# First norm of a decoder block: squares, row sums and the reciprocal root laid out anew over ScalarE, VectorE, GpSimd and TensorE

## The chip, the cores and the metric

The kernel runs on all 8 cores of one Trainium2 chip, 4 on each of its two dies. Every core computes its own 64 of the 512 output tokens. The metric is the device time in microseconds of the slowest core. Three runs of the kernel before took 716.8, 717.0 and 717.34 us; the median is 717.0 us.

## The reference

A hybrid decoder block: a SwiGLU feed-forward half step, then two token mixers (a chunked gated linear attention and a sparse attention over chosen keys) that are merged, then a second SwiGLU half step and a last norm. Only its beginning matters here:

```python
def rmsnorm(x, g):
    x32 = x.astype(jnp.float32)
    y = x32 * lax.rsqrt(jnp.mean(x32 * x32, axis=-1, keepdims=True) + EPS)
    return (y * g.astype(jnp.float32)).astype(x.dtype)

def swiglu(x, w_gate, w_up, w_down):
    return (jax.nn.silu(x @ w_gate) * (x @ w_up)) @ w_down

h = h + 0.5 * swiglu(rmsnorm(h, norm_ffn1[l]), ffn1_w_gate[l], ffn1_w_up[l], ffn1_w_down[l])
u = rmsnorm(h, norm_mix[l])
```

D_MODEL is 1024 and the inner width of the feed-forward 2816. Each core carries 528 token columns through this part.

## The kernel before, in words

The hidden state lies transposed: `hT` holds 8 tiles (features in the 128 partitions) of 528 tokens. A product with a weight is made in three fp32r terms, so that little accuracy is lost: a value x is split into a rounded part `xh` and a remainder `xl`, a weight `raw` into `wh` and `wl`, and TensorE adds wh·xh + wh·xl + wl·xh (`chunk_mm`, L752). One weight tile of 1024 columns is one step g of the list `STREAM`: gate 0, up 0, gate 1, up 1 and so on, then the tiles of the down projection. A step over the hidden state is 8 parts k of 6 matmuls of 264 columns, 48 in all; it fills two PSUM banks. The trace view shows two matmuls of one kind as a pair, so a step is 24 pairs and a part k is 3.

The norm is not applied to the input. The gain g is folded into `xh` and `xl`, the products are made from those, and the factor of each token (`rstd`, the reciprocal root of the mean square) is multiplied onto the result when it leaves PSUM (`normed`, L1222). So TensorE can start before the norm is known, but it may write a pair of PSUM banks again only when their last content has been read with `rstd`: there are three pairs for the first steps, so g = 0, 1 and 2 can run without the norm, and g = 3 waits for the evacuation of g = 0 (`s["evac"]`).

Who does what in the first 60 us, by program order of each engine:

- SyncE issues the loads: the first weight, then pairs of tiles of `hT` with the second weight between the first and the second pair, the third weight, then constants.
- ScalarE loads `vecs` (gains) and `ident` (a 128x128 identity) by its own DMA queue, rounds weights (`hi`, L474) and the hidden state (`gained`, L477), squares tiles 4 to 7 (L483), and takes the root (L487). Its functions need tables: Sqrt and Sigmoid each have a table load ahead of their first use.
- GpSimd (POOL) makes the weight remainders (`lo`, L416), all but that of g = 0, and squares tiles 0 to 3 (L425).
- VectorE (DVE) makes `wl` of g = 0 (L1226), the 8 `xl` (L1200), adds the 8 squares into `ssum` (L1209, L1212), and takes the reciprocal of 528 columns (`inv_rms`, L1216).
- TensorE runs 14 matmuls on a constant as a warm-up (L790), then g = 0 and 1 interleaved in halves (k 0 to 3 of both, k 4 to 7 of both), then `norm_sum` (L760), which sums `ssum` over the partitions with the constant matrix `mean` (1/1024) as weights and so leaves the mean squares of all 528 tokens in every partition, then g = 2, 3, ...

```python
elif g == 0:
    for ks in (range(0, 4), range(4, 8)):
        chunk_mm(0, KT, xh, xl, (s["x_lo"], 0), ks)
        chunk_mm(1, KT, xh, xl, None, ks)
    norm_sum(0)
```

After the fourth weight on, loading is by rounds: SyncE loads a weight when the remainder three steps earlier is done (`w_lo`), ScalarE rounds it when TensorE has used the step three earlier (`w_used`), GpSimd makes the remainder. At g = 5 TensorE makes a small product for the position bias (L812), which is a good mark for the end of the first six steps.

## Time and profile before

| | value |
|---|---|
| median of the 3 runs | 717.0 us |
| the profiled execution's own time | 717.7 us |
| its span on its slowest core (core 2) | 715.9 us |
| spans of the 8 cores | 705.0 to 715.9 us |
| TensorE busy on core 2 | 687.1 us (96%) |
| VectorE, ScalarE, GpSimd busy | 40%, 29%, 28% |

The span goes from the first to the last instruction of a core; the time has 1.8 us more around it. Times within the span are read from its start. In the rows, PE is TensorE's matmul, PEld its weight load, DVE is VectorE, ACT ScalarE, POOL GpSimd, SP SyncE. A number in square brackets behind a row is the idle time of the engine ahead of it, with what ended it. PEclk is the granted clock of TensorE as a share of its full 2.4 GHz; 0.50 is its other level, 1.2 GHz.

### The profile page before, as it was taken

How to read it: one execution, taken by the hardware profiler on the slowest of the kernel's cores; microseconds unless marked ns; L12 is line 12 of the kernel's file. 1: busy time of each engine (PE TensorE's matmuls, PEld its weight loads, DVE VectorE, ACT ScalarE, POOL GpSimd, SP SyncE). 2: the span in 40 equal slices, each digit the busy share in tenths (PEclk: the TensorE clock that was granted, in tenths of full speed). 3: DMA queues.
4: the chain of work that ended last, by engine and by line, in shares of the span. 5: the costliest groups of instructions: out<-in, count | busy, mean ns of one | idle time of the engine just before them, and what ended most of it. 6: DMA issues, size and time to landing. Idle time of an engine off the chain costs nothing. (4 is left out here: it accounts for less than half of the span.)

```text
span 715.9 us, 11384 instructions; the slowest of 8 cores (705.0 to 715.9 us)
## 1 busy us (share of the span) xinstructions
PE 687.1 (96%) x5027; PEld 585.2 (82%) x5027; DVE 283.5 (40%) x345; ACT 207.5 (29%) x322; POOL 201.2 (28%) x140
## 2 busy tenths in 40 slices
PE   6799999999999999999999989989999999999976
PEld 6799999899999999999999988824666767753343
DVE  4773353354235433542354866393433000021101
ACT  5332322222222222222222633116644231111010
POOL 3333533542454245434542542010090000000000
PEclk7799999999999999999999999999999999999988
DMA  8135944843552144214321423465991999799992
GB/s 257 53 108 130 224 121 99 268 136 103 160 176 76 45 108 142 60 45 131 120 60 45 133 86 106 164 209 203 317 336 33 321 301 322 265 320 320 336 345 111
DMA packets 24505, 123.44 MB, mean 172 GB/s; under 512 B 2864, under 2 KB 5680, under 8 KB 19976
## 3 DMA queue, kind: packets, MB, share of 16 engines
q1 hardware_dynamic: 23344, 121.14, 52.9%
q10 hardware_dynamic: 1112, 1.57, 0.7%
q8 instruction: 40, 0.66, 0.4%
q14 instruction: 9, 0.07, 0.0%
HBM read 122.42 MB, written 0.28 MB: 171 GB/s over the span
## 5 line engine op out<-in xcount | busy, mean ns | idle before, releaser
L416 POOL TENSOR_TENSOR wl<-raw,wh 128x1024 fp32r<-128x1024 f32 (+2 forms) x96 | 175.4, 1830 | 261.3 <-ACT wh L474 261.3
L752 PE MATMUL pb<-xh,wh 128*128 128x264 f32 x784 | 164.0, 291 | 9.0 <-DVE xl L1200 6.8
L752 PE MATMUL pb<-xl,wh 128*128 128x264 f32 x784 | 162.2, 289 | 0.0
L752 PE MATMUL pb<-xh,wl 128*128 128x264 f32 x784 | 161.7, 288 | 0.0
L474 ACT ACTIVATE wh<-raw 128x1024 fp32r<-128x1024 f32 (+2 forms) x97 | 80.6, 831 | 257.4 <-PE pb L752 233.4
L752 PEld LDWEIGHTS pb<-xh,wh 128*128 128x128 f32 x784 | 124.5, 192 | 11.9 <-issue 5.9
L752 PEld LDWEIGHTS pb<-xl,wh 128*128 128x128 f32 x784 | 124.0, 192 | 0.0
L752 PEld LDWEIGHTS pb<-xh,wl 128*128 128x128 f32 x784 | 123.6, 192 | 0.0
L752 PE MATMUL pb<-ah,wh 128*128 128x264 f32 x352 | 71.9, 285 | 0.0
L752 PE MATMUL pb<-ah,wl 128*128 128x264 f32 x352 | 71.6, 285 | 0.0
L752 PE MATMUL pb<-al,wh 128*128 128x264 f32 x352 | 71.6, 285 | 0.0
L1261 DVE SCALAR_TENSOR_TENSOR hT<-pb,hT 128x528 f32<-128x528 f32 x48 | 33.6, 706 | 71.7 <-PE pb L752 71.7
L752 PEld LDWEIGHTS pb<-ah,wh 128*128 128x128 f32 x352 | 54.8, 188 | 0.2
L752 PEld LDWEIGHTS pb<-al,wh 128*128 128x128 f32 x352 | 54.6, 188 | 0.0
L752 PEld LDWEIGHTS pb<-ah,wl 128*128 128x128 f32 x352 | 54.5, 188 | 0.0
L1240 DVE TENSOR_TENSOR g<-zg,sg 128x528 f32<-128x528 f32 x22 | 42.1, 1916 | 19.6 <-ACT sg L524 19.6
L1010 PE MATMUL pb<-pT,utok 128*128 128x256 f32 x192 | 44.7, 379 | 0.0
L1249 DVE TENSOR_TENSOR al<-actf,ah 128x528 fp32r<-128x528 f32 x22 | 35.7, 1622 | 19.3 <-ACT ah L528 19.3
L1222 DVE TENSOR_TENSOR zg<-pb,rstd 128x528 f32<-128x528 f32 x22 | 15.6, 707 | 61.2 <-PE pb L752 61.1
L1010 PEld LDWEIGHTS pb<-pT,utok 128*128 128x128 f32 x192 | 34.8, 190 | 4.2
L774 PE MATMUL pb<-ring,u 128*64 128x512 f32 (+1 forms) x176 | 34.2, 540 | 2.4 <-DMA ring<-in_w_own 2.4
L991 PE MATMUL pb<-u,qkT 128*128 128x264 f32 x128 | 29.6, 388 | 0.0
(253 smaller groups left out, 623.9 us busy)
## 6 DMA issues: line engine op xcount, KB each, us to landing
ring<-in_w_own SPq DMA_DIRECT2D x19, 2048.0 KB, 13.5
raw<-in_w_up SPq DMA_DIRECT2D x44, 512.0 KB, 4.0
ring<-in_w_own SPq DMA_DIRECT2D x20, 512.0 KB, 5.5
raw<-in_w_down SPq DMA_DIRECT2D x32, 256.0 KB, 2.7
late_gla<-in_w_own SPq DMA_DIRECT2D x3, 2048.0 KB, 16.1
late_bias<-in_w_own SPq DMA_DIRECT2D x3, 2048.0 KB, 18.6
late_rows<-in_w_own SPq DMA_DIRECT2D x3, 2048.0 KB, 18.0
ring<-in_w_own SPq DMA_DIRECT2D x4, 1536.0 KB, 22.8
```

The lines of the kernel that those rows point to most:

```text
L416: pool.tensor_tensor(wl[:, g % SPLIT, 0:cols], raw[:, g % RAW, 0:cols], f(wh[:, g % SPLIT, 0:cols]), ALU.subtract).then_inc(s["w_lo"], 1)
L474: act.activation(wh[:, g % SPLIT, 0:cols], raw[:, g % RAW, 0:cols], ACT.Copy).then_inc(s["w_hi"], 1)
L752: mm = pe.matmul(pb[:, b + i, 0:HALF], w, x[:, k, i * HALF:(i + 1) * HALF], start=k == 0 and n == 0, stop=k == kts - 1 and n == 2)
L774: mm = pe.matmul(pb[g * OWN:(g + 1) * OWN, bank, 0:n], x(k0 + k), ring_at(name)[:, c:c + n], start=k0 + k == 0, stop=k0 + k == KT - 1)
L991: mm = pe.matmul(pb[:, 2 * (t % 2) + i, 0:HALF], qkT[:, k, t * P:(t + 1) * P], u[:, k, i * HALF:(i + 1) * HALF], start=k == 0, stop=k == K ...
L1010: mm = pe.matmul(out(pb[:, bank, 0:PART]), utok[0:n, c - 1, m * P:(m + 1) * P], rows(pT[0:n, c - 1, :]), start=False, stop=c == len(CHUNKS ...
L1222: dve.tensor_tensor(two(dst), wide(PAIR[g]), two(rstd[:, :]), ALU.mult).then_inc(s["evac"], 1)
L1240: dve.tensor_tensor(g2[:, :], zg[:, :], sg[:, :], ALU.mult).then_inc(s["gated"], 1)
L1249: dve.tensor_tensor(al[:, k, :], actf[:, :], f(ah[:, k, :]), ALU.subtract).then_inc(s["act_lo"], 1)
L1261: dve.scalar_tensor_tensor(out=two(hT[:, m, :]), in0=wide(PAIR[g]), scalar=0.5, in1=two(hT[:, m, :]), op0=ALU.mult, op1=ALU.add).then_inc( ...
```

## The change

The first norm is computed in another way, over "few numbers". All 8 squares of it are made by ScalarE, each into a buffer of its own (`first_sq`, the first of them `ssum` itself), so 7 additions on VectorE are left, and the copy L1209 goes. GpSimd does nothing until those additions are through; `wl` of g = 1 and 2 are made by VectorE. TensorE then sums with the roles exchanged: 6 matmuls whose weights are 88 token columns of `ssum` and whose moving operand is one column of `mean`. That leaves each token's mean square once, as an 88x6 block. Root (ScalarE) and reciprocal (VectorE) work on that block. A second set of 6 matmuls spreads it: the weights are one column of the block broadcast to 128 columns, the moving operand is an 88x88 part of the identity; the result, every token's factor in every partition, is copied from PSUM to `rstd` by ScalarE. Both sets stand inside step g = 2, behind its parts k 0 to 1 and k 2 to 4. The Sigmoid table is loaded between the root and that copy. The warm-up has 30 matmuls in place of 14. `ident` is loaded by SyncE behind the third weight, and the second weight is loaded behind the second pair of `hT` tiles; ScalarE rounds it behind `xh` of tile 3 in place of tile 1. The second norm, before the mixers, is kept as it was.

```diff
-WARMUP = 14
-CONSTS = 4
+WARMUP = 30
+CONSTS = 5
+SPAN, SPANS = 88, NT // 88
...
+        first_sq = [ssum, *sq, zg, sg, g2, actf, rstd]
...
                 sp.dma_start(hT[:, 2 * n:2 * n + 2, :], io["xT"][:, 2 * n:2 * n + 2, :]).then_inc(h_in[n], 16)
-                if n == 0:
+                if n == 1:
                     stream(1)
...
-            for t, name in ((admit, "admit"), (stack, "stack"), (masks, "lvlmask"), (wlr, "w_lr")):
+            for t, name in ((ident, "ident"), (admit, "admit"), (stack, "stack"), (masks, "lvlmask"), (wlr, "w_lr")):
...
             pool.memset(mean[:, :], 1.0 / D).then_inc(s["ones_ok"], 1)
-            pool.wait_ge(s["w_lo"], 1)
-            lo(1)
-            for m in range(KT // 2):
-                if m % 2 == 0:
-                    pool.wait_ge(h_in[m // 2], 16)
-                pool.tensor_tensor(sq_of(0, m)[:, :], hT[:, m, :], hT[:, m, :], ALU.mult).then_inc(s["squared_p"], 1)
-            for g in range(2, G_END):
+            pool.wait_ge(s["w_lo"], SPLIT)
+            pool.wait_ge(s["ss_acc"], KT - 1)
+            for g in range(SPLIT, G_END):
...
-            act.dma_start(vecs[:, :], io["vecs"]).then_inc(s["consts"], 16)
-            act.dma_start(ident[:, :], io["ident"]).then_inc(s["consts"], 16)
+            act.dma_start(vecs[:, :], io["vecs"]).then_inc(s["vecs_in"], 16)
...
+            def first_square(m):
+                act.activation(first_sq[m][:, :], hT[:, m, :], ACT.Square).then_inc(s["squared"], 1)
...
                 gained(m, V_FFN1)
-                if m == 1:
+                if m == 3:
                     hi(1)
-            for m in range(KT // 2, KT):
-                square(0, m)
-                if m == KT // 2:
-                    hi(2)
+                elif m in (5, 7):
+                    first_square(m // 2 - 2)
+            first_square(2)
+            hi(2)
+            for m in range(3, KT):
+                first_square(m)
             hi(SPLIT)
             act.wait_ge(s["eps_ok"], 1)
             act.activation(rms2[:, :], eps[:, :], ACT.Sqrt)
             act.wait_ge(s["ss_sum"], 1)
-            root(two(sq[0][:, :]), wide(4), s["rms_ok"])
+            act.activation(rms_few, pb[0:SPAN, 4, 0:SPANS], ACT.Sqrt, bias=eps[0:SPAN, :]).then_inc(s["rms_ok"], 1)
+            act.activation(frms[:, :], eps[:, :], ACT.Sigmoid)
+            act.wait_ge(s["spread"], 1)
+            act.activation(two(rstd[:, :]), wide(4), ACT.Copy).then_inc(s["rstd_ok"], 1)
...
+            def few_sums():
+                pe.wait_ge(s["ss_acc"], KT - 1)
+                for i in range(SPANS):
+                    mm = pe.matmul(pb[0:SPAN, 4, i:i + 1], ssum[:, i * SPAN:(i + 1) * SPAN], mean[:, 0:1], start=True, stop=True)
+                mm.then_inc(s["ss_sum"], 1)
+
+            def spread_few():
+                pe.wait_ge(s["consts2"], 16 * CONSTS)
+                pe.wait_ge(s["few_ok"], 1)
+                for i in range(SPANS):
+                    o = i % 3 * SPAN
+                    mm = pe.matmul(pb[:, 4 + i // 3, o:o + SPAN], rstd_few[:, i:i + 1].to_broadcast([SPAN, P]),
+                                   ident[0:SPAN, 0:SPAN], start=True, stop=True)
+                mm.then_inc(s["spread"], 1)
...
-                    norm_sum(0)
+                elif g == 2:
+                    chunk_mm(2, KT, xh, xl, None, range(0, 2))
+                    few_sums()
+                    chunk_mm(2, KT, xh, xl, None, range(2, 5))
+                    spread_few()
+                    chunk_mm(2, KT, xh, xl, None, range(5, KT))
...
+            lo(0)
+            dve.wait_ge(s["vecs_in"], 16)
             for m in range(KT):
                 x_low(m, V_FFN1, 0)
-            for m in range(KT):
-                add_square(0, m)
-            inv_rms(0)
+                if m == 3:
+                    lo(1)
+            for m in range(1, KT):
+                if m == 4:
+                    lo(2)
+                first_add(m)
+            dve.wait_ge(s["rms_ok"], 1)
+            dve.reciprocal(rstd_few, rms_few).then_inc(s["few_ok"], 1)
+            dve.wait_ge(s["rstd_ok"], 1)
```

On TensorE, at the end of steps 0 and 1, the program of before has one group of two matmuls for the norm, ahead of step 2:

```order
L752 MATMUL pb<-xh,wl 128x264 x2
L752 MATMUL pb<-xh,wh 128x264 x2
L752 MATMUL pb<-xl,wh 128x264 x2
L752 MATMUL pb<-xh,wl 128x264 x2
L760 MATMUL pb<-ssum,mean 128x264 x2
L752 MATMUL pb<-xh,wh 128x264 x2
L752 MATMUL pb<-xl,wh 128x264 x2
L752 MATMUL pb<-xh,wl 128x264 x2
```

The changed program has, inside step 2 (from the last pair of its part k = 1 on), the sums (L761), three parts k of step 2, and the spreading (L769; `few_64` is the block of reciprocals):

```order
L753 MATMUL pb<-xh,wl 128x264 x2
L761 MATMUL pb<-mean,ssum 88x1 x6
L753 MATMUL pb<-xh,wh 128x264 x2
L753 MATMUL pb<-xl,wh 128x264 x2
L753 MATMUL pb<-xh,wl 128x264 x2
L753 MATMUL pb<-xh,wh 128x264 x2
L753 MATMUL pb<-xl,wh 128x264 x2
L753 MATMUL pb<-xh,wl 128x264 x2
L753 MATMUL pb<-xh,wh 128x264 x2
L753 MATMUL pb<-xl,wh 128x264 x2
L753 MATMUL pb<-xh,wl 128x264 x2
L769 MATMUL pb<-ident,few_64 128x88 x6
```

The wait for the sum of squares has moved 6 pairs down TensorE's program, and a second wait, for the reciprocals, stands 9 pairs behind it.

On VectorE, from the remainders of the hidden state to the reciprocal, before:

```order
L1200 SCALAR_TENSOR_TENSOR xl<-hT,vecs,xh 128x528 x8
L1209 COPY ssum<-sq_88 128x528
L1212 TENSOR_TENSOR ssum<-ssum,sq_89 128x528
L1212 TENSOR_TENSOR ssum<-ssum,zg 128x528
L1212 TENSOR_TENSOR ssum<-ssum,sg 128x528
L1212 TENSOR_TENSOR ssum<-ssum,g_85 128x528
L1212 TENSOR_TENSOR ssum<-ssum,actf 128x528
L1212 TENSOR_TENSOR ssum<-ssum,sq_88 128x528
L1212 TENSOR_TENSOR ssum<-ssum,sq_89 128x528
L1216 RECIPROCAL rstd<-sq_88 128x528
```

The same stretch of VectorE in the changed program:

```order
L1221 SCALAR_TENSOR_TENSOR xl<-hT,vecs,xh 128x528 x4
L1247 TENSOR_TENSOR wl<-raw,wh 128x1024
L1221 SCALAR_TENSOR_TENSOR xl<-hT,vecs,xh 128x528 x4
L1228 TENSOR_TENSOR ssum<-ssum,sq_88 128x528
L1228 TENSOR_TENSOR ssum<-ssum,sq_89 128x528
L1228 TENSOR_TENSOR ssum<-ssum,zg 128x528
L1247 TENSOR_TENSOR wl<-raw,wh 128x1024
L1228 TENSOR_TENSOR ssum<-ssum,sg 128x528
L1228 TENSOR_TENSOR ssum<-ssum,g_85 128x528
L1228 TENSOR_TENSOR ssum<-ssum,actf 128x528
L1228 TENSOR_TENSOR ssum<-ssum,rstd 128x528
L1260 RECIPROCAL few_64<-few_63 88x6
```

Two weight remainders (L1247) have come in, the copy has gone, and the reciprocal has 6 columns in place of 528.

## Rows read from the trace of the kernel before

**Rows 1.** Waits of TensorE over the whole span: waited for, total, times, longest.
```profile
PE pb L752 <- DVE xl L1200: 6.8, 3, 3.9
PE pb L760 <- DVE ssum L1212: 4.2, 1, 4.2
```
**Rows 2.** Timeline of TensorE on core 2: start us, us, what, count.
```profile
1.00 5.63 PE L790 MATMUL pb<-mean 128*128 128x128 f32 x28 [1.00 <-POOL mean L419]
10.58 0.78 PE L752 MATMUL pb<-xh,wh 128*128 128x264 f32 x2 [3.95 <-DVE xl L1200]
...
19.70 0.41 PE L752 MATMUL pb<-xh,wh 128*128 128x264 f32 x2
...
26.80 0.41 PE L752 MATMUL pb<-xh,wl 128*128 128x264 f32 x2
31.36 2.13 PE L760 MATMUL pb<-ssum,mean 128*128 128x264 f32 x4 [4.15 <-DVE ssum L1212]
...
58.27 1.02 PE L812 MATMUL pb<-oneh,relb 32*8 32x512 f32 x2
```
**Rows 3.** Stretches of core 2: length, busy PE PEld DVE ACT POOL; PEclk, DMA.
```profile
10.00:15.00 5.00, 3.63 (x15) 3.36 (x16) 3.86 (x4) 3.36 (x6) 3.65 (x2) 0.50 1.00 320
30.00:35.00 5.00, 3.65 (x12) 3.24 (x13) 1.94 (x3) 1.46 (x2) 0.00 (x0) 0.50 0.00 0
40.00:45.00 5.00, 5.00 (x43) 5.00 (x43) 4.22 (x4) 1.79 (x3) 4.27 (x2) 1.00 0.53 175
```
**Rows 4.** Timeline of VectorE on core 2.
```profile
5.89 1.23 DVE L1226 TENSOR_TENSOR wl<-raw,wh 128x1024 fp32r<-128x1024 f32 x1 [5.02 <-ACT wh L474]
9.66 1.45 DVE L1200 SCALAR_TENSOR_TENSOR xl<-hT,vecs,xh 128x528 fp32r<-128x528 f32 x2 [2.55 <-ACT xh L477]
12.25 10.82 DVE L1200 SCALAR_TENSOR_TENSOR xl<-hT,vecs,xh 128x528 fp32r<-128x528 f32 x6 [1.14 <-ACT xh L477]
...
29.78 1.52 DVE L1212 TENSOR_TENSOR ssum<-ssum,sq 128x528 f32<-128x528 f32 x2
34.26 3.45 DVE L1216 RECIPROCAL rstd<-sq 128x528 f32<-128x528 f32 x1 [2.95 <-ACT sq L487]
```
**Rows 5.** Timeline of GpSimd on core 2, first weight remainder.
```profile
11.35 2.38 POOL L416 TENSOR_TENSOR wl<-raw,wh 128x1024 fp32r<-128x1024 f32 x1 [10.40 <-ACT wh L474]
```
**Rows 6.** Timeline of ScalarE on core 2.
```profile
8.81 1.36 ACT L477 ACTIVATE xh<-hT,vecs 128x528 fp32r<-128x528 f32 x2 [2.95 <-DMA ident<-in_ident]
...
14.20 2.71 ACT L477 ACTIVATE xh<-hT,vecs 128x528 fp32r<-128x528 f32 x4 [1.35 <-DMA hT<-in_xT]
16.82 0.63 ACT L483 ACTIVATE g<-hT 128x528 f32<-128x528 f32 x1
...
33.52 0.70 ACT L487 ACTIVATE sq<-pb,eps 128x528 f32<-128x528 f32 x1 [6.15 <-PE pb L760]
34.24 1.28 ACT L524 ACT_TABLE_LOAD   x1
```
**Rows 7.** DMA issues between 1.1 and 2.3 us, core 2: KB, us to landing.
```profile
hT<-in_xT SPq DMA_DIRECT2D x1, 528.0 KB, 7.4
...
raw<-in_w_up SPq DMA_DIRECT2D x1, 512.0 KB, 8.5
```
**Rows 8.** Forms of fp32 matmuls: ns min/median/max, first and last start.
```profile
L790 PEld LDWEIGHTS pb<-mean x28: 192/333/333, 1.0 to 6.2; 128*128 128x128 f32 x28
L1161 PE MATMUL pb<-mean,h2s x32: 167/197/197, 646.4 to 647.3; 128*64 128x1 f32 x32
L1189 PEld LDWEIGHTS pb<-fsq,stack x4: 206/216/224, 710.6 to 711.8; 128*128 128x128 f32 x4
```
**Rows 9.** The chain that ended last, fp32 transposes of 128x128: start, us, records.
```profile
486.57 0.59 PE pb L766 x4
```
**Rows 10.** Timeline of VectorE on core 6, first remainders.
```profile
11.74 1.45 DVE L1200 SCALAR_TENSOR_TENSOR xl<-hT,vecs,xh 128x528 fp32r<-128x528 f32 x2 [3.09 <-ACT xh L477]
```
**Rows 11.** The chain that ended last, its end on core 2: start, us.
```profile
668.92 35.09 DMA ring<-in_w_own
```

More of the change, by code:

```diff
@@ L174, in build @@
         blast = put("blast", [P, GH])
-        nmax = put("nmax", [P, TILES])
-        rowsum = put("rowsum", [P, TILES])
+        few = [put(f"few{i}", [P, 8]) for i in range(2)]
+        rms_few, rstd_few = (x[0:SPAN, 0:SPANS] for x in few)
+        nmax, rowsum = (x[:, 0:TILES] for x in few)
         rinv = put("rinv", [P, TILES])
@@ L320, in ring_at @@
             return late[s_][:, :] if s_ in late else ring[:, s_, :]
-        names = """consts consts2 biases w_hi w_lo w_used evac x_hi x_lo squared squared_p ss_acc ss_sum rms_ok
-            rstd_ok eps_ok lvl_cast ones_ok anew zh_ok wz_ok mz_ok ukeep_ok um_ok prm_ok ul_ok prm_in pl_ok gnorm_in
+        names = """vecs_in consts2 biases w_hi w_lo w_used evac x_hi x_lo squared ss_acc ss_sum rms_ok
+            few_ok spread rstd_ok eps_ok lvl_cast ones_ok anew zh_ok wz_ok mz_ok ukeep_ok um_ok prm_ok ul_ok prm_in pl_ok gnorm_in
             sig gated gated2 act_hi act_lo line_mm line_ok line_st strip_in uown_g uown_ok u_ok hown_ok iw_mm iw_ok
@@ L478, in gained, with square @@
                    .then_inc(s["x_hi"], 1)
-            def square(n, m):
-                if n or m >= 6:
-                    act.wait_ge(s["ss_acc"], n * KT + m - 1 if n else m - 5)
-                act.activation(sq_of(n, m)[:, :], hT[:, m, :], ACT.Square).then_inc(s["squared"], 1)
+            def first_square(m):
+                act.activation(first_sq[m][:, :], hT[:, m, :], ACT.Square).then_inc(s["squared"], 1)
+            def square(m):
+                act.wait_ge(s["ss_acc"], KT - 1 + max(0, m - 1))
+                act.activation(sq[m % 2][:, :], hT[:, m, :], ACT.Square).then_inc(s["squared"], 1)
             def root(out, mean_square, then):
@@ L489, in _ @@
             hi(0)
-            act.wait_ge(s["consts"], 32)
+            act.wait_ge(s["vecs_in"], 16)
             for m in range(KT):
@@ L532, in _ @@
                     gained(m, V_MIX)
-                    square(1, m)
+                    square(m)
             act.wait_ge(s["act_lo"], FT)
@@ L1201, in x_low, with first_add, add_square @@
                                          op0=ALU.mult, op1=ALU.subtract).then_inc(s["x_lo"], 1)
-            def add_square(n, m):
-                if n == 0 and m < KT // 2:
-                    dve.wait_ge(s["squared_p"], m + 1)
-                else:
-                    dve.wait_ge(s["squared"], KT // 2 * n + m + 1 if n else m - KT // 2 + 1)
-                if m == 0:
-                    dve.tensor_copy(ssum[:, :], sq_of(n, 0)[:, :]).then_inc(s["ss_acc"], 1)
-                else:
-                    dve.wait_ge(s["ss_acc"], KT * n + m)
-                    dve.tensor_tensor(ssum[:, :], ssum[:, :], sq_of(n, m)[:, :], ALU.add).then_inc(s["ss_acc"], 1)
-            def inv_rms(n):
-                dve.wait_ge(s["rms_ok"], n + 1)
-                dve.reciprocal(rstd[:, :], sq[0][:, :]).then_inc(s["rstd_ok"], 1)
-                dve.wait_ge(s["rstd_ok"], n + 1)
+            def first_add(m):
+                dve.wait_ge(s["squared"], m + 1)
+                if m > 1:
+                    dve.wait_ge(s["ss_acc"], m - 1)
+                dve.tensor_tensor(ssum[:, :], ssum[:, :], first_sq[m][:, :], ALU.add).then_inc(s["ss_acc"], 1)
+            def add_square(m):
+                dve.wait_ge(s["squared"], KT + m + 1)
+                if m == 0:
+                    dve.tensor_copy(ssum[:, :], sq[0][:, :]).then_inc(s["ss_acc"], 1)
+                else:
+                    dve.wait_ge(s["ss_acc"], KT - 1 + m)
+                    dve.tensor_tensor(ssum[:, :], ssum[:, :], sq[m % 2][:, :], ALU.add).then_inc(s["ss_acc"], 1)
             def normed(dst, g):
@@ L1271, in _ @@
                               ALU.mult).then_inc(s["uown_g"], 1)
-            inv_rms(1)
+            dve.wait_ge(s["rms_ok"], 2)
+            dve.reciprocal(rstd[:, :], sq[0][:, :]).then_inc(s["rstd_ok"], 1)
+            dve.wait_ge(s["rstd_ok"], 2)
             dve.wait_ge(s["uown_g"], 1)
```

18 lines of the change are left out of this document (8 added, 10 removed).

## The prediction

> **What bounds the kernel now.** The first view is the busy time: TensorE works 687.1 of 715.9 us, so what TensorE loses is what can be won. The second is its waits [rows 1]: the two largest of the whole span belong to this prelude, `xl` before the first steps and the sum of squares before the second step. The third is its timeline [rows 2]. Warm-up until 6.63, then idle until `xl` of tile 0 comes at 10.58; steps 0 and 1 until about 27.1; idle 4.15 us until 31.36; the norm sum; then steps 2 to 5 until the bias product at 58.27. The fourth is the granted clock [rows 3]: it is 0.50, that is 1.2 GHz, in 10 to 15 us and again in 30 to 35, behind the two idle stretches, and 1.00 from 40 on. From row 19.70 on (full level) 29 more pairs begin until 26.80, so a pair takes (26.80 - 19.70) / 29 = 0.245 us, a part k 0.735, a step 5.88. In 40 to 45 us PE is busy for all 5.00 us, and no wait is shown until 58.2, so steps 3 to 5 took 17.6 us and step 3 began at 58.27 - 17.6 - 0.1 = 40.6. That is the mark against which I count. Ideally three steps take 17.6 us; from the first matmul at 10.58 to 40.6 they took 30.
>
> Why the sum is late stands in the other timelines. An `xl` takes 0.73 us while GpSimd is idle (1.45 for 2) and 10.82 / 6 = 1.80 once GpSimd works at 11.35 [rows 4, 5]. The eight additions follow, 0.76 each when undisturbed (1.52 for 2), the last ending at 31.30. The reciprocal over 528 columns then costs 3.45 more, under the cover of step 2.
>
> **The change, part by part (core 2, the slowest).**
>
> Start of data. ScalarE began `xh` at 8.81, put down to `ident` [rows 6]; the first `hT` pair had landed at 1.17 + 7.4 = 8.6 [rows 7]. So taking `ident` off saves 0.2 us at the head. The second weight landed at 1.64 + 8.5 = 10.1; the second pair of `hT` now has that place. `xh` of tiles 0 and 1 run 8.6 to 10.0, `xl` of them end at 10.1 and 10.9, tiles 2 and 3 at 11.9 and 12.6. The weight rounding behind tile 3 ends at 12.8, its remainder on VectorE (1.23 us, as in rows 4) at 14.1.
>
> Warm-up. The weight load of the warm-up reads 333 ns at the median and 192 at the least [rows 8]; its first matmuls ran at the low level although PEclk shows 1.00 there, its last at the high one. The 16 added matmuls are 32 records. At the high level a 128-column fp32 record costs what the transposes show, 0.59 / 4 = 0.147 us [rows 9]: 32 x 0.147 = 4.7, end 6.63 + 4.7 = 11.3. At the pace of the whole old warm-up, 5.63 / 28 = 0.20, it would be 6.4 and the end 13.0. I take 11.3. That is later than the first `xl` (10.1), so TensorE starts 0.7 us later than before, but without the idle stretch, and at the high level.
>
> Steps 0 and 1. k 0 at 11.3, k 1 at 12.0, k 2 at 12.8, k 3 until 14.2. The four parts of step 1 start at 14.2 (its remainder is ready at 14.1) and end at 17.2; the last four of step 0 need `xl` 5 to 8. The third `hT` pair came at 14.2 [rows 6]: `xh` 4 and 5 until 15.5, one square (0.63), `xh` 6 and 7 until 17.4, last `xl` 18.2. TensorE asks for it at 19.4. So step 0 ends at 20.1 and step 1 at 23.0, against 27.1: 4.1 us won, all of it by clock and by the missing idle time.
>
> Sum of squares. ScalarE's squares are 2 to 3 us ahead of the additions. VectorE: additions 1 to 3 until 20.9 (0.81 from start to start), the remainder of step 2 until 22.2, four additions until 25.4. Before it was 31.3. Two parts of step 2 run until 24.5, so TensorE idles 0.9 us; both falls of the level before stood behind idle stretches of about 4 us [rows 2, 3], so I count none here.
>
> Six sums: 12 records with 88 weight columns and one moving column. No row shows this. From below, 32 records with 64 columns began within 0.9 us, 646.4 to 647.3 [rows 8], 0.03 each, together 0.4. From above, a 128-column load with one moving column took 0.216, together 2.6. I take 0.10 each, 1.2, between the 64-column case and the transposes' 0.147 for 128. The Trainium skill, "TensorE: Matmul & The Clock Gate", section "LDWEIGHTS (loading the stationary operand)", has the load take columns / 1.2 in ns, 73 for 88 columns; 12 of those are 0.9, an estimate by that page, and the mark would come 0.3 us earlier. By that rule 64 columns take 53 ns, and the trace shows less than that from start to start.
>
> Sums end 26.6. Root, reciprocal: the fixed cost of tiny instructions, about 0.8 us with handovers, ready at 27.4. The three parts k 2 to 4 cover it until 28.8. Then the spreading, 12 records of 128 weight columns: at 0.147 it is 1.8, end 30.6; from below 12 x 0.07 (88 moving columns against the transposes' 128 with the load hidden), 0.9; from above 2.6. The Sigmoid table (1.28 us, [rows 6]) is loaded from 27.2 and hidden. The copy to `rstd` takes 0.70 like the root of the same shape, until 31.4; VectorE evacuates step 0 until 32.2. k 5 to 7 run until 32.8, so step 3 begins at 32.8, with 0.6 us to spare. If that cover is gone, each us of delay in this chain is a us.
>
> Off the path: the reciprocal over 528 columns (3.45) goes, but it was covered by step 2. GpSimd starts its first remainder, step 3's, at 25.4 and has it at 27.8, 5 us early; step 4's can only be rounded behind the first Sigmoid, at about 33.8, its remainder ends at 36.5 against a need at 38.7. The fifth weight load behind `rstd_ok` is issued 6 us earlier than at 37.7. The second norm is unchanged.
>
> **The sum.** Step 3 at 32.8 instead of 40.6: 7.8 us. On core 6 the first `xl` stood 2.1 us later than on core 2 [rows 4, 10]. There TensorE would start with `xl` at about 12.3, only 1.0 us behind core 2, and the later sum of squares takes little of that back; I estimate 8.8 us of gain, so the cores with late data gain more and core 2 stays the slowest. What follows is bound by TensorE until 440 us and its loads are released by TensorE's progress, so the gain is carried to the end one for one: 717.7 - 7.8 = 709.9. This execution is 0.7 us above the median of the runs shown, so the median after is forecast at 709.2.
>
> **Rivals.** First, the small matmuls and the warm-up cost their upper ends: 1.4 + 0.8 us for sums and spreading, and up to 1.7 for the warm-up, less about 0.9 that the wait for the sum takes back. The chain through the reciprocals then has no slack. The gain is 4.8, the time 712.2. For it speaks that the only 128-column load next to a one-column operand took 0.216. Against it, the 64-column case.
>
> Second, they cost their lower ends, 0.8 + 0.9 less; the gain is 9.5 and the time 707.5. Then the evacuation of step 0 becomes the late one and keeps up to 0.5 us back: 708.
>
> Third, the end absorbs it. The chain ends with a weight load that took 35.09 us to land [rows 11]; the last stretch is close to DMA-bound by that row. If those transfers stood in a line that began independent of the prelude, half the gain would go: 713. Against it: that load was issued only at 668.92, when TensorE freed its buffer, so it moves with TensorE.
>
> Fourth, the change does not do what it says: VectorE is slow for another reason than GpSimd. Then the last `xl` comes at 23 and the sum at 30; TensorE idles 5 us and the level falls again. Only the first idle stretch is won, 2 us: 715. Against it: 0.73 and 1.80 in one timeline, with GpSimd's first instruction between them [rows 4, 5].
>
> Fifth, slower than before: the spreading's weights are one column read 128 times, and no row shows such a read. If it costs a bank or address conflict for each column, all of it is TensorE's own time. It turns the gain into a loss from (1.8 + 7.8) / 12 = 0.80 us a record. At 1.0 us the 12 records take 12, 10.2 more than counted, and the time is 719.4.
>
> **How the numbers follow.** Forecast 0.60 (its own range 708 to 711.5), first rival 0.16, second 0.12, third 0.06, fourth 0.03, fifth 0.03. The range 706.5 to 712.6 holds the forecast, the second and most of the first. A measurement of this kernel can tell 0.2%, 1.4 us, from no change: faster by more 0.94 (the fourth case is on the edge), within it 0.03, slower 0.03.
>
> **What would show it.** Right: PEclk 1.00 from the first step on, no 0.50 in 30 to 35; `xl` at 0.73 to 0.76 throughout; the last addition at about 25.4; step 3 at about 32.8 and the bias product at 50.5 on core 2. Each small group's length shows between its neighbours' starts. Wrong: an idle stretch before the six sums of more than 2 us, one before step 3 (the evacuation late), or a difference at the bias product that is not there at the end of the span.

## The result, and the profile after

The kernel after takes 709.3 us where the kernel before, on the same chip, takes 717.2. Its runs that enter the comparison took 708.61, 709.27 and 710.01 us; a fourth, of 777.47 us, ran with one die at a granted clock of 0.82 to 0.86 and is left out, as such disturbed runs are left out of every time below that stands beside a ratio. The ratio is 0.989, with a 95% interval of 0.987 to 0.991, so the kernel is faster by 1.1%. The forecast was 709.2 us, within 706.5 to 712.6.

The profiled execution took 709.27 us. A small table shows how each core's span divides at one landmark, the first instruction of the bias product (58.27 us on core 2 in [rows 2]), below called the mark:

| | before | after |
|---|---|---|
| mark, mean of 8 cores | 58.8 us | 49.8 us |
| mark on core 2, on core 6 | 58.3, 60.8 us | 49.4, 51.2 us |
| from the mark to the end, mean of 8 cores | 651.9 us | 653.3 us |
| span of core 2, of core 6 | 715.9, 714.0 us | 701.2, 707.5 us |
| span, mean of 8 cores | 710.7 us | 703.1 us |
| slowest core | 2 | 6 |

The head of the page of after, for its slowest core: busy time of the engines, and TensorE's granted clock in 40 slices.

```profile
PE 681.8 (96%) x5079; PEld 583.6 (82%) x5079; DVE 272.2 (38%) x346; ACT 209.6 (30%) x328; POOL 190.8 (27%) x134
PEclk9999999999999999999999999999999999999998
```

TensorE's timeline on core 2, after: start, length, what, count, and in brackets the idle time ahead with what ended it. It answers to [rows 2].

```profile
0.99 9.38 PE L806 MATMUL pb<-mean 128*128 128x128 f32 x60 [0.99 <-POOL mean L418]
10.60 0.48 PE L753 MATMUL pb<-xh,wh 128*128 128x264 f32 x2 [0.22 <-DVE xl L1221]
...
23.86 0.40 PE L753 MATMUL pb<-xh,wl 128*128 128x264 f32 x2
24.94 1.10 PE L761 MATMUL pb<-mean,ssum 128*88 128x1 f32 x12 [0.67 <-DVE ssum L1228]
25.90 0.49 PE L753 MATMUL pb<-xh,wh 128*128 128x264 f32 x2
...
28.17 1.47 PE L769 MATMUL pb<-ident,few 88*128 88x88 f32 x12
29.43 0.49 PE L753 MATMUL pb<-xh,wh 128*128 128x264 f32 x2
...
49.42 1.02 PE L833 MATMUL pb<-oneh,relb 32*8 32x512 f32 x2
```

Two idle stretches of about 4 us have become 0.22 and 0.67 us on core 2; on the other cores the one ahead of step 0 is 0 to 2.50 us long. The length of a small group is read from its start to its neighbour's, since the lengths shown overlap: the sums take 25.90 - 24.94 = 0.96 us, the spreading 29.43 - 28.17 = 1.26 us. The stretches of core 2 say the same of the clock (columns as in [rows 3]; the share behind the counts is the granted clock):

```profile
10.00:15.00 5.00, 4.77 (x38) 4.40 (x37) 3.71 (x5) 3.21 (x6) 0.00 (x0) 1.00 1.00 286
...
30.00:35.00 5.00, 5.00 (x43) 5.00 (x42) 3.19 (x5) 2.54 (x5) 2.26 (x1) 1.00 0.56 159
```

Both stretches stood at 0.50 before [rows 3]. Seven cores have 1.00 from 10 to 45 us. Core 6, which had idled 1.93 us ahead of step 0, has 0.73 in 10 to 15 and 0.93 in 15 to 20 us. VectorE's timeline on core 2, after, answers to [rows 4]:

```profile
9.69 2.81 DVE L1221 SCALAR_TENSOR_TENSOR xl<-hT,vecs,xh 128x528 fp32r<-128x528 f32 x4 [2.90 <-ACT xh L471]
...
24.17 0.71 DVE L1228 TENSOR_TENSOR ssum<-ssum,rstd 128x528 f32<-128x528 f32 x1
26.37 0.19 DVE L1260 RECIPROCAL few<-few 88x6 f32<-88x6 f32 x1 [1.49 <-ACT few L503]
30.32 0.71 DVE L1241 TENSOR_TENSOR zg<-pb,rstd 128x528 f32<-128x528 f32 x1 [3.77 <-ACT rstd L506]
```

An `xl` takes 2.81 / 4 = 0.70 us; six of them had taken 10.82. The last addition ends at 24.88 instead of 31.30, and the reciprocal costs 0.19 us instead of 3.45. ScalarE's timeline on core 2, after [rows 6]:

```profile
8.84 2.67 ACT L471 ACTIVATE xh<-hT,vecs 128x528 fp32r<-128x528 f32 x4 [3.31 <-DMA hT<-in_xT]
...
26.07 0.26 ACT L503 ACTIVATE few<-pb,eps 88x6 f32<-88x6 f32 x1 [1.53 <-PE pb L761]
26.35 1.28 ACT L504 ACT_TABLE_LOAD   x1
...
29.68 0.61 ACT L506 ACTIVATE rstd<-pb 128x528 f32<-128x528 f32 x1 [1.83 <-PE pb L769]
```

The first row is now ended by `hT` and not by `ident`. The table load lies in the gap between root and copy, where it costs nothing.

### The profile page after: what moved, and what is told of

Its sections match the earlier page's. It is cut to its first block and busy times, and to the rows that moved or that the text cites. A ratio compares the mean times of both kernels' runs of the same rounds, so it can differ in the third digit from the quotient of the medians.

```text
span 707.5 us, 11489 instructions; the slowest of 8 cores (698.7 to 707.5 us)
## 1 busy us (share of the span) xinstructions
PE 681.8 (96%) x5079; PEld 583.6 (82%) x5079; DVE 272.2 (38%) x346; ACT 209.6 (30%) x328; POOL 190.8 (27%) x134
## 5 line engine op out<-in xcount | busy, mean ns | idle before, releaser
L415 POOL TENSOR_TENSOR wl<-raw,wh 128x1024 fp32r<-128x1024 f32 (+2 forms) x94 | 170.9, 1822 | 263.1 <-ACT wh L468 237.8
L753 PE MATMUL pb<-xh,wh 128*128 128x264 f32 x784 | 161.5, 287 | 5.2 <-DVE xl L1221 4.0
L753 PEld LDWEIGHTS pb<-xh,wh 128*128 128x128 f32 x784 | 122.5, 189 | 7.2 <-issue 3.1
L753 PEld LDWEIGHTS pb<-xl,wh 128*128 128x128 f32 x784 | 122.2, 189 | 0.0
L790 PE MATMUL pb<-ring,u 128*64 128x512 f32 (+1 forms) x176 | 32.5, 519 | 2.2 <-DMA ring<-in_w_own 2.2
```

The lines of the kernel that those rows point to most:

```text
L415: pool.tensor_tensor(wl[:, g % SPLIT, 0:cols], raw[:, g % RAW, 0:cols], f(wh[:, g % SPLIT, 0:cols]), ALU.subtract).then_inc(s["w_lo"], 1)
L753: mm = pe.matmul(pb[:, b + i, 0:HALF], w, x[:, k, i * HALF:(i + 1) * HALF], start=k == 0 and n == 0, stop=k == kts - 1 and n == 2)
L790: mm = pe.matmul(pb[g * OWN:(g + 1) * OWN, bank, 0:n], x(k0 + k), ring_at(name)[:, c:c + n], start=k0 + k == 0, stop=k0 + k == KT - 1)
```

## The experiments

Twelve runs were made on three further chips (e5 and e6 repeat after and before, e8 repeats e2; on the first and third chip after itself was not run). Each time is set against the kernel before on the same chip, which took 727.7 us on the first (e1 to e4), 764.6 on the second (e5 to e8) and 722.7 on the third (e9 to e12). On the second chip two cores of one die had a granted clock of about 0.86 in every run of every kernel, so its times are compared only with one another, and there is no ratio for them. The main measure is the mark, mean of the 8 cores: 58.8 and 59.0 in two profiles of before, 49.8 and 49.9 in two of after. The arrival of the first data moves it: the first `xl` started at 8.4 to 12.0 us, from core to core and from run to run. So a single core's mark is compared only together with it, and means agree to some tenths.

### e1: the changed kernel with the short warm-up

```diff
-WARMUP = 30
+WARMUP = 14
```

> The changed kernel with 14 warm-up matmuls instead of 30. Theory (the warm-up buys the high level of the clock for steps 0 and 1, the rest of the gain comes from the sum of squares): the warm-up ends at 6.6 us, the first step starts at about 10.4 on core 2 at the low level and stays there for some 5 to 9 us; steps 0 and 1 end 3 to 4 us later than the 23.4 us of the changed kernel, the wait of 0.7 to 1 us ahead of the six sums goes, so the bias product on core 2 comes 2.5 to 3 us later, at about 52.2 instead of 49.4, and the time is about 712. Rival (the sum of squares alone sets step 3, warm-up worth nothing): bias product within 0.5 us of 49.4, time 709.6.

Measured: mark 50.8 us, 720.2 us, ratio 0.990 (0.987 to 0.994). Two views of core 7, where the data came late (first `xl` at 10.70): TensorE's timeline, and two stretches.

```profile
0.99 6.13 PE L806 MATMUL pb<-mean 128*128 128x128 f32 x28 [0.99 <-POOL mean L418]
11.62 0.78 PE L753 MATMUL pb<-xh,wh 128*128 128x264 f32 x2 [4.49 <-DVE xl L1221]
```

```profile
10.00:15.00 5.00, 3.38 (x15) 3.41 (x16) 4.03 (x5) 3.71 (x6) 0.00 (x0) 0.52 1.01 306
15.00:20.00 5.00, 5.00 (x36) 5.00 (x35) 3.99 (x6) 5.00 (x9) 0.00 (x0) 0.80 1.00 339
```

This core idled 4.49 us, worked at the low level and had its mark at 54.3 (48.8 in after). Core 2 had its first `xl` at 8.89, idled 2.83 us, had a clock of 0.67 in 10 to 15 us and 1.00 behind it, and its mark was 48.9, no later than after's 49.4. So the long warm-up pays where the data come late. In the mean over the cores it is worth about 1 us, clearly less than the 2.5 to 3 expected.

### e2 and e8: the full-width norm at the new place

The sum keeps `mean` as weights, root and reciprocal run over 528 columns, and the spreading and the copy are gone; the place inside step 2 stays. e8 repeats e2 beside after (e5) on one chip.

```diff
-                for i in range(SPANS):
-                    mm = pe.matmul(pb[0:SPAN, 4, i:i + 1], ssum[:, i * SPAN:(i + 1) * SPAN], mean[:, 0:1], start=True, stop=True)
+                for i in range(2):
+                    mm = pe.matmul(pb[:, 4 + i, 0:HALF], mean[:, :], ssum[:, i * HALF:(i + 1) * HALF], start=True, stop=True)
...
-            dve.reciprocal(rstd_few, rms_few).then_inc(s["few_ok"], 1)
+            dve.reciprocal(rstd[:, :], sq[0][:, :]).then_inc(s["rstd_ok"], 1)
```

> The changed kernel, but with the old norm arithmetic at the new place inside step 2: two matmuls of 264 columns with the constant matrix as weights, root and reciprocal over 528 columns, no spreading. Theory (the few numbers save nothing on TensorE's path, as step 2 covers the long reciprocal): sums 1.0 us instead of 1.0, no spreading (1.26 us less on TensorE), but the reciprocal ends at about 30.4 and the evacuation of step 0 at 31.1 on core 2; step 3 starts at about 31.2 against 31.65: bias product 0.3 to 0.6 us earlier, time 709.2, same within what can be measured. Rival (the chain of root and reciprocal is on the path, as the change's few numbers suppose): step 3 starts 2 us or more later than 31.65, bias product at 51.5 or later, time 712.

> The changed kernel with the full-width norm inside step 2 (two sums over 264 columns, root and reciprocal over 528, no spreading), beside the changed kernel on one chip. Its first profile had the bias product at 49.2 as a mean of the cores and a ratio of 0.9825. Theory (the long reciprocal is covered by step 2, the spreading is not free): bias product 0.5 to 1.0 us earlier than the changed kernel's in this job and the time 0.3 to 1.0 us less. Rival (the few numbers pay): later, and the time more by 0.5 or more.

Measured: e2 has the mark at 49.2 us and 714.4 us, ratio 0.983 (0.978 to 0.987). e8 has the mark at 49.6, where e5 has 49.9, and a time of 755.75 where e5 has 755.55. VectorE's timeline of e2 on core 2, and TensorE's wait there:

```profile
25.73 3.45 DVE L1252 RECIPROCAL rstd<-sq 128x528 f32<-128x528 f32 x1 [2.10 <-ACT sq L483]
29.21 0.71 DVE L1233 TENSOR_TENSOR zg<-pb,rstd 128x528 f32<-128x528 f32 x1
```

```profile
PE pb L751 <- DVE zg L1233: 0.6, 1, 0.6
```

The long reciprocal costs TensorE 0.4 to 0.6 us of waiting, on seven of the 8 cores. In exchange it does without the 1.26 us of spreading. (Step 3 of after begins at 31.71 us on core 2; the 31.65 in the expectation is 0.06 too low.) So the part that gives the change its name, the few numbers, wins nothing that these runs can tell; the gain has to lie in the other parts, the place of the sum among them, which e2 keeps.

### e3: GpSimd squares the first four tiles again

```diff
+            for m in range(KT // 2):
+                if m % 2 == 0:
+                    pool.wait_ge(h_in[m // 2], 16)
+                pool.tensor_tensor(first_sq[m][:, :], hT[:, m, :], hT[:, m, :], ALU.mult).then_inc(s["ones_ok"], 1)
```

> The changed kernel, but GpSimd squares tiles 0 to 3 again while VectorE makes the remainders; ScalarE squares only 4 to 7. Theory (GpSimd at work is what slows VectorE's instructions with two SBUF inputs): the xl of tiles 0 to 3 take about 1.5 to 1.8 us each instead of 0.70, so they end at about 15.5 instead of 12.5 on core 2, the remainder of step 1 at 17, the last addition at about 27; TensorE idles 3 us in steps 0 and 1 and 0 to 1 ahead of the sums; bias product 2.5 to 3.5 us later than 49.4, time about 712.5. Rival (VectorE was slow for another reason): xl stay at 0.70, nothing moves, time 709.6, or less as ScalarE has four squares fewer.

Measured: mark 51.2 us, 717.6 us, ratio 0.987 (0.983 to 0.991). VectorE's and GpSimd's timelines on core 2:

```profile
8.75 5.24 DVE L1222 SCALAR_TENSOR_TENSOR xl<-hT,vecs,xh 128x528 fp32r<-128x528 f32 x4 [2.15 <-ACT xh L475]
```

```profile
7.88 1.07 POOL L422 TENSOR_TENSOR ssum<-hT 128x528 f32<-128x528 f32 x1 [6.94 <-DMA hT<-in_xT]
8.91 3.03 POOL L422 TENSOR_TENSOR sq<-hT 128x528 f32<-128x528 f32 x2
11.90 1.53 POOL L422 TENSOR_TENSOR zg<-hT 128x528 f32<-128x528 f32 x1
```

Four `xl` take 5.24 us, 1.31 each against 0.70, and GpSimd works beside nearly all of that. One square takes it 1.07 us with VectorE idle for most of it, and 1.5 beside VectorE, so both lose. TensorE waits for `xl` on every core, 1.3 to 3.2 us in 3 or 4 pieces. The cause is the expected one; the size is smaller, 1.3 us of mean mark where 2.5 to 3.5 were expected. With it came a relief for ScalarE, which has four squares fewer: the last addition ends at 24.3 on core 2, 0.6 before after's. And the data came 0.6 us earlier here than in after (first `xl` at 9.6 against 10.2 in the mean). So 1.3 is a lower bound for what an idle GpSimd gives.

It is also a bound for the squares alone, as e3 leaves the weight remainders of steps 1 and 2 on VectorE. The trace of before shows that the remainders cost VectorE more. Its six late `xl` on core 2 started at 12.25, 14.21, 15.70, 17.19, 18.68 and 20.17 us: the four beside squares took 1.49 from start to start, the last one, beside a remainder, took 2.90. One of the additions met the next remainder:

```profile
25.96 2.90 DVE L1212 TENSOR_TENSOR ssum<-ssum,g 128x528 f32<-128x528 f32 x1
25.93 2.37 POOL L416 TENSOR_TENSOR wl<-raw,wh 128x1024 fp32r<-128x1024 f32 x1 [3.43 <-ACT wh L474]
```

The additions ahead of it and behind it take 0.71. So this one remainder of GpSimd made the sum of squares 2.2 us late, and it did so on all 8 cores (2.90 to 2.92 us). No run put the remainders back alone.

### e4: the kernel before with the long warm-up

```diff
-WARMUP = 14
+WARMUP = 30
```

> The kernel before with 30 warm-up matmuls and nothing else changed. Theory (in the kernel before, the sum of squares at 31.3 us sets the start of step 2, so a faster start is lost in the wait): steps 0 and 1 end about 3 us earlier, the idle time ahead of the norm sum grows from 4.2 to about 7 us, the level of the clock falls all the same; bias product on core 2 within 0.5 us of 58.3, time 717. Rival (the warm-up is worth its clock gain by itself): bias product 3 us earlier, time 714.

Measured: mark 59.0 us, 726.2 us, ratio 0.999 (0.996 to 1.001). TensorE's waits and two stretches on core 2:

```profile
PE pb L752 <- DVE xl L1200: 6.5, 4, 2.1
PE pb L760 <- DVE ssum L1212: 4.3, 1, 4.3
```

```profile
15.00:20.00 5.00, 3.07 (x15) 2.86 (x16) 5.00 (x4) 4.48 (x7) 5.00 (x4) 0.73 1.00 329
...
35.00:40.00 5.00, 5.00 (x33) 5.00 (x33) 4.16 (x2) 2.02 (x3) 0.00 (x0) 0.72 0.01 3
```

TensorE starts at the high level and is starved at once: `xl` comes each 1.8 us, it waits three times up to 18 us (1.77, 2.12 and 0.49 us; the fourth wait, of 2.09, belongs to the second norm at 422 us), and the level falls all the same. Then the sum is as late as before. The same edit that is worth about 1 us in the new kernel (e1) is worth nothing in the old one.

### e5, e6 and e7: after, before, and after with a warm-up of 68

e5 is the changed kernel and e6 the kernel before, again; e7 pushes the whole prelude back.

```diff
-WARMUP = 30
+WARMUP = 68
```

> The changed kernel once more, to have its profile and time beside those of the experiments on one chip. Theory (the gain is the prelude's and is carried to the end one for one): bias product at 49 to 51 us on all cores, 8 to 10 us earlier on the mean of the cores than the kernel before in the same job, and the mean span shorter by the same within 1.5 us; ratio to the kernel before 0.987 to 0.989. Rival (the end gives back part of it, as the 1.4 us by which the mean stretch from the bias product to the end was longer in the first profile): that stretch is again longer by 1 us or more.

> The kernel before once more, for its profile on the same chip. Both theories: bias product at 57.5 to 61 us. The stretch from the bias product to the end, as a mean of the cores, is what the changed kernel's is held against: equal within 1 us by the theory of full pass-through, shorter by 1 us or more by the rival.

> The changed kernel with 68 warm-up matmuls: 38 more of 0.234 us (the first profile shows 32 records more in 3.75 us), so TensorE's first step starts at 19.3 us on all cores instead of 10.4 to 12. Everything else is ready by then. Full pass-through: the bias product is late by the same 7 to 8 us (the wait ahead of the sums goes) at 56.5 to 57.5 on all cores, and the time is longer than the changed kernel's by 7 to 8 us. Rival (the weight loads of the end stand in a line of their own and absorb half of the prelude): the time is longer by 4 us or less although the bias product is late by 7.

| | mark | from the mark to the end | time |
|---|---|---|---|
| e6, before | 59.0 us | 666.2 us | 764.0 us (eleven other runs of before on this chip: 764.55) |
| e5, after | 49.9 us | 667.6 us | 755.55 us |
| e7, after, warm-up 68 | 56.6 us | 666.5 us | 761.9 us |

From e5 to e7 the mark moves by 6.7 us and the time by 6.4; from before to after 9.1 and, against 764.55, 9.0. What the prelude wins or loses arrives at the end, by 0.95 and 0.99. Were half of it absorbed, e7 would have cost 3.4. The expectation of e7 was 7 to 8 us in both; its warm-up ended at 18.9 us on core 2, not at 19.3. These times are set by the two cores at 0.86, so they are checked on cores 0 to 3 below, under "What the parts are worth".

### e9: the old order of loads

```diff
-                if n == 1:
+                if n == 0:
                     stream(1)
...
+            act.dma_start(ident[:, :], io["ident"]).then_inc(s["vecs_in"], 16)
```

> The changed kernel with the loads of the kernel before: ident by ScalarE's queue and waited for ahead of the first xh, the second weight loaded behind the first pair of hT tiles and rounded behind xh of tile 1. Theory (late xl of tiles 2 and 3 and ident hold up TensorE's first parts, but the sum of squares sets step 3 within 1 us): the first xl 0.2 us later, xl of tiles 2 and 3 about 1.5 us later, TensorE waits about 1 to 1.5 us in step 0, the wait ahead of the sums goes; bias product 0.3 to 1.0 us later than the 49.8 and 49.9 that the changed kernel had as a mean of the cores. Rival (loads are hidden anyway): within 0.2 us.

Measured: mark 51.5 us, 713.3 us, ratio 0.987 (0.984 to 0.989). VectorE's timeline on core 2:

```profile
9.94 1.45 DVE L1223 SCALAR_TENSOR_TENSOR xl<-hT,vecs,xh 128x528 fp32r<-128x528 f32 x2 [3.15 <-ACT xh L472]
12.47 1.45 DVE L1223 SCALAR_TENSOR_TENSOR xl<-hT,vecs,xh 128x528 fp32r<-128x528 f32 x2 [1.08 <-ACT xh L472]
```

The second pair of `xl` starts at 12.47, where after's ran on from the first pair at 11.1. TensorE waits 0.4 to 3.9 us for `xl` on all 8 cores (in after 0.2 to 2.5 on six). The mark is 1.6 us later, more than expected. Part is arrival: the first `xl` stands at 10.4 in the mean here and at 10.2 in after. Over all profiles it stands at 10.4 in the five with the old order of loads and at 9.8 in the nine with the new one, so that part is probably itself an effect of the order, and it was priced too low.

### e10: the kernel before, its sum moved inside step 2

```diff
-                    norm_sum(0)
+                elif g == 2:
+                    chunk_mm(2, KT, xh, xl, None, range(0, 4))
+                    norm_sum(0)
+                    chunk_mm(2, KT, xh, xl, None, range(4, KT))
```

> The kernel before with one edit: the norm sum stands inside step 2, behind its parts k 0 to 3, instead of ahead of it. Theory (half of the idle stretch can be filled by order alone): TensorE goes on until about 30 us on core 2, idles 1 to 1.5 us instead of 4.2, the clock stays at its high level, the long reciprocal and the evacuation of step 0 end at about 37.6 and step 3 starts at 37.7 instead of 40.6; bias product as a mean of the cores 55.5 to 56.5 instead of 58.8 to 59.0, time 0.4% less. Rival (what counts is only when the sum is ready, as TensorE's order only moves the wait): bias product within 0.5 us of 59, as the chain root, reciprocal, evacuation then stalls step 3 by what was filled.

Measured: mark 57.2 us (55.5 to 56.5 expected), 718.5 us, ratio 0.995 (0.994 to 0.997). TensorE's timeline on core 2, and a stretch:

```profile
33.62 1.16 PE L760 MATMUL pb<-ssum,mean 128*128 128x264 f32 x4 [1.34 <-DVE ssum L1215]
...
39.79 0.51 PE L752 MATMUL pb<-xh,wh 128*128 128x264 f32 x2 [2.11 <-DVE zg L1225]
```

```profile
35.00:40.00 5.00, 2.89 (x24) 2.69 (x23) 4.16 (x2) 2.02 (x3) 0.00 (x0) 1.00 0.01 2
```

The wait of 4.2 us shrinks to 1.34 and the clock stays at 1.00 on core 2, until 45 us. On cores 0, 4, 5 and 7 it sinks behind these stretches, to 0.66, 0.66, 0.90 and 0.84 in 40 to 45 us. Then the full-width root and reciprocal come too late for step 3, and 2.1 us of the wait are back at another line, on all 8 cores. So reordering alone wins 1.7 us, with the old engines behind it.

### e11 and e12: the place of the sum in the changed kernel

e11 is e2 with the sum ahead of step 2, as before. e12 is after with the six sums one part later:

```diff
-                    chunk_mm(2, KT, xh, xl, None, range(0, 2))
+                    chunk_mm(2, KT, xh, xl, None, range(0, 3))
                     few_sums()
-                    chunk_mm(2, KT, xh, xl, None, range(2, 5))
+                    chunk_mm(2, KT, xh, xl, None, range(3, 5))
```

> The changed kernel with full-width norm (as the kernel of the full-norm experiments), but with the two sums ahead of step 2, where the kernel before had them. Theory (the place is worth what TensorE idles there): TensorE ends step 1 at 22 to 23 us and idles 1 to 2.5 us until the last addition; bias product 0.5 to 1.5 us later than the 49.2 and 49.6 of those experiments, at about 50.4. Rival (the place is worth nothing once the sum comes early): within 0.3 us of them.

> The changed kernel with its six sums one part later in step 2, behind k 0 to 2; the spreading stays behind k 4. Theory (the 0.3 to 0.7 us of idle time ahead of the sums is filled and the slack of 1.6 us between reciprocal and spreading pays for it): no wait ahead of the sums, bias product 0.2 to 0.6 us earlier than the changed kernel's 49.8, ratio to the kernel before as good as or better than the changed kernel's. Rival (the chain is full, so the wait reappears ahead of the spreading or of step 3): same within 0.1 us, and a wait of PE for the reciprocals or the evacuation shows.

Measured: e11 has the mark at 50.0 us and 714.2 us, ratio 0.988 (0.987 to 0.990). TensorE waits 1.0 to 2.4 us for `ssum` on every core; core 2:

```profile
PE pb L759 <- DVE ssum L1218: 1.7, 1, 1.7
```

That is 0.4 to 0.8 us behind e8 and e2: with the sum this early, its place matters little. e12 has the mark at 49.6 us and 712.5 us, ratio 0.987 (0.985 to 0.989). TensorE's timeline on core 2:

```profile
24.62 1.03 PE L761 MATMUL pb<-mean,ssum 128*88 128x1 f32 x12
25.51 0.49 PE L753 MATMUL pb<-xh,wh 128*128 128x264 f32 x2
...
27.05 1.47 PE L769 MATMUL pb<-ident,few 88*128 88x88 f32 x12
```

No core waits ahead of the sums any more; in after two did, 0.21 and 0.67 us. The mark is 0.2 to 0.3 us earlier than after's, which is within what the arrival of the data moves, and in the time e12 and after cannot be told apart.

### What the parts are worth

In us of mean mark. The whole change moves it by 9.0 to 9.1.

| part | on the kernel before | in the changed kernel |
|---|---|---|
| longer warm-up | 0.0 (e4) | 1.0 (e1) |
| place of the sum inside step 2 | 1.7 (e10) | 0.4 to 0.8 (e11) |
| GpSimd idle | not tried | at least 1.3, its squares alone (e3) |
| order of the loads | not tried | 1.6 (e9) |
| few numbers instead of full width | not tried | about 0 (e2, e8) |

Taken out one by one, the parts add up to some 4.5 us, half of the gain. They overlap: each wait in the old prelude hides another behind it, so one part alone meets the next wait (e4, e10), and with one part missing the others still carry most. The remaining parts, the weight remainders moved off GpSimd, all squares on ScalarE, and seven additions without the copy ahead of them, were not run alone. How the other half of the gain divides among these and the overlaps is not shown.

The marks come from one profile each. The spans of cores 0 to 3 check them over many runs, because these four kept a granted clock above 0.95 in nearly every run (four runs in which one or more did not are left out). In us, the mark and the mean span of cores 0 to 3, and their difference:

| chip | kernel | mark | span | mark to end |
|---|---|---|---|---|
| second | before (e6 and the others of before) | 58.6 | 712.0 | 653.4 |
| | after (e5) | 49.2 | 702.9 | 653.7 |
| | full width (e8) | 49.1 | 702.8 | 653.7 |
| | warm-up 68 (e7) | 56.1 | 710.1 | 654.0 |
| first | before, warm-up 30 (e4) | 58.7 | 714.2 | 655.6 |
| | warm-up 14 (e1) | 50.2 | 705.2 | 655.0 |
| | full width (e2) | 49.1 | 703.6 | 654.5 |
| | squares on GpSimd (e3) | 50.8 | 705.7 | 655.0 |
| third | before, sum moved (e10) | 56.9 | 711.4 | 654.5 |
| | old loads (e9) | 51.4 | 705.5 | 654.1 |
| | sum ahead (e11) | 50.0 | 704.9 | 655.0 |
| | sum later (e12) | 49.3 | 703.6 | 654.3 |

On each chip the last column is the same within 1.1 us while the marks differ by 7 to 10. So what a kernel wins up to the mark it has at the end, on cores that no lower clock touched.

## Why the prediction was right, and where it was not

The time was forecast at 709.2 us and came at 709.3. The mechanism is the one foretold: step 3 earlier because `xl` and the additions run at full pace and the clock stays up (on seven of the 8 cores). Two terms missed in opposite directions by about 1 us each, and a third statement was wrong; that the time met the forecast to 0.1 us is luck, as the three runs themselves spread over 1.4 us. Core 2, step by step:

| step | predicted | measured |
|---|---|---|
| end of warm-up | 11.3 | 10.37 |
| end of the first `xl` | 10.1 | 10.4 |
| end of step 1 | 23.0 | 22.65 |
| last addition ends | 25.4 | 24.88 |
| idle ahead of the sums | 0.9 | 0.67 |
| six sums | 1.2 | 0.96 |
| reciprocals ready | 27.4 | 26.56 |
| spreading, start and length | 28.8, 1.8 | 28.17, 1.26 |
| copy ends, evacuation of step 0 ends | 31.4, 32.2 | 30.29, 31.03 |
| step 3 begins | 32.8 | 31.71 |
| mark | 50.5 | 49.42 |

- **The late sum, the two falls of the clock, and the cure.** Right. `xl` at 0.70 us and PEclk at 1.00 in 10 to 15 and 30 to 35 us are the two rows that were named. That GpSimd slows VectorE was argued from two durations in one timeline; e3 shows it for the squares by putting them back, and the 2.90 us addition above shows it for the remainders. The prediction had only the slow `xl`; it did not see that one addition took 2.2 us longer too. It also counted eight additions where there are seven and a copy, and the 6.8 us of [rows 1] include a wait of 2.10 us at the second norm, so 4.7 of them belong to the prelude. Neither slip enters the sum.
- **The price of small fp32 matmuls.** This is the term of the sum that was mis-sized. The warm-up was priced at 0.147 us a record, from the transposes [rows 9]. Its 32 more records took 9.38 - 5.63 = 3.75 us, 0.117 each. The spreading was priced at the same 0.147 and took 1.26 / 12 = 0.105. The sums were put at 0.10 and took 0.080. The same trace of before had a row nearer to this than the one chosen, in the chain that ended last, four transposes of the same shape at 0.11 each:

```profile
580.17 0.44 PE pb L766 x4
```

Step 3 began 1.1 us early: 0.5 of it from additions that ended sooner, 0.2 from the sums, 0.5 from the spreading, less 0.15 for the parts k between them. The cheap warm-up is not in it, as TensorE had to wait for the last addition anyway. The 0.8 us for root and reciprocal had no row behind it; they took 26.56 - 25.90 = 0.66 and were covered. The gain on core 2 at the mark was 8.85 us where 7.8 were counted. That lies on the side of the second rival, the lower ends, though only part of the way to its 9.5; the evacuation of step 0 did not become late.

- **A rule on the sums.** The twelve records of the sums took 0.96 us. By the Trainium skill, "TensorE: Matmul & The Clock Gate", section "LDWEIGHTS (loading the stationary operand)", a load takes its columns / 1.2 in ns: an estimate of 0.9 for 12 loads of 88 columns and of 1.28 for 12 of 128. The trace agrees in both, with 0.96 and 1.26. It does not for the 64-column records of [rows 8], as the prediction says: their loads began between 646.0 and 647.3 us, 0.04 us apart, and the rule gives 0.053.
- **The slack.** Right in size. The evacuation of step 0 ends at 31.03, 0.68 us ahead of step 3, against 0.6 foretold. It is thin: in e2, with the full-width reciprocal in the same place, TensorE waits 0.6 us there. Not foretold were waits of 0.36 to 0.73 us for the remainder of step 1's weight, on cores 1, 3, 5 and 7.
- **"What follows carries the gain one for one."** Nearly. Where two kernels were timed side by side for this, 0.99 and 0.95 of the mark's movement reached the end (e5, e6, e7), and the rival in which the end absorbs half falls. But in the pair of profiles shown, the mean over the cores gained 9.1 us at the mark and 7.7 at the end, and the time gained 7.9. This missing 1 us offsets the 1 us that the mark gained beyond the forecast, which is why the sum of the prediction met the time so closely.
- **"Core 2 stays the slowest."** Wrong. Core 6 won 9.6 us up to its mark, more than the 8.8 foretold, and still ended last. Core 2's own span fell by 14.7 us, not by the 7.8 of the sum. Over the three runs of after the last core was 6, 2 and 0, so the order of the cores is not decided in the prelude.

Two stretches of core 2 show what else differed there, of before and then of after:

```profile
460.00:510.00 50.00, 47.44 (x252) 26.14 (x253) 27.99 (x56) 23.37 (x38) 2.25 (x5) 0.97 0.61 205
660.00:700.00 40.00, 35.07 (x215) 16.80 (x213) 2.74 (x4) 4.33 (x7) 0.00 (x0) 0.91 0.99 347
```

```profile
460.00:510.00 50.00, 49.13 (x250) 26.78 (x248) 29.08 (x48) 31.42 (x48) 5.29 (x13) 1.00 0.87 299
660.00:700.00 40.00, 28.41 (x216) 16.55 (x215) 3.13 (x7) 3.96 (x10) 0.00 (x0) 0.94 0.70 242
```

In before, core 2's granted clock sank to 0.97 around 460 to 510 us and to 0.91 in 660 to 700; in after it was 1.00 and 0.94. Core 6 went the other way in 660 to 700 us, from 0.96 to 0.91, and it waited longer for weights. TensorE's waits on core 6, of before and then of after (us in total, times, longest):

```profile
PE pb L1180 <- DMA late_gla<-in_w_own: 2.4, 1, 2.4
PE pb L774 <- DMA ring<-in_w_own: 2.2, 1, 2.2
...
PE pb L1180 <- DMA late_rows<-in_w_own: 1.2, 1, 1.2
```

```profile
PE pb L1201 <- DMA ring<-in_w_own: 2.7, 1, 2.7
PE pb L1201 <- DMA late_gla<-in_w_own: 2.4, 1, 2.4
PE pb L790 <- DMA ring<-in_w_own: 2.2, 1, 2.2
PE pb L1201 <- DMA late_tokens<-in_w_own: 2.1, 1, 2.1
PE pb L1201 <- DMA late_rows<-in_w_own: 2.0, 1, 2.0
```

All of TensorE's waits for a DMA together rose on core 6 from 9.1 to 11.4 us, and in the mean of the 8 cores from 7.9 to 9.5. This would account for the 1.4 us by which the stretch behind the mark was longer in after. But on the second chip these waits were small in both kernels (2.1 us in before, 1.8 in after), the stretch was again 1.4 us longer in the pair of profiles, and over all runs of cores 0 to 3 there it was not (653.4 and 653.7, table above). On the chip of the result, after has 653.0 for these cores over its four runs, where the one profile of before has 652.8. So the 1.4 us look like the scatter of single executions: e5 and e7, which differ in nothing behind the mark, are 1.1 us apart. **It stays open** what the waits for DMA had to do with it.

## What to carry to other kernels

When a starved prelude has several waits in a row, price each part by what is late next: warming TensorE up or moving the sum wins little alone, and together with a fed VectorE it wins 9 us. Keep GpSimd idle while VectorE makes the operands that TensorE waits for, even if GpSimd's own work is then done by a busier engine; look for single VectorE instructions that take several times their usual length beside it. Before shrinking an operation that lies under cover (here a reciprocal of 3.45 us), see whether placing it earlier does the same; here the full-width form at the new place was as fast and needs no spreading.
